# Expanding latents by three fp32r passes instead of fp32 matmuls in an eight-core decoder layer, with the page work and the loads around it rearranged

### Which function is being tuned?

```python
def decompress(latent, lw):
    kv = (latent @ lw['w_kvb']).reshape(*latent.shape[:-1], H_A, NOPE_DIM + V_DIM)
    return rmsnorm(kv[..., :NOPE_DIM], lw['g_kn']), kv[..., NOPE_DIM:]

def mla_prompt(q_nope, q_rope, latent, k_rope, lw):
    k_nope, v = decompress(latent, lw)          # 512 prompt tokens
    ...                                          # causal softmax(q.k) v, 8 heads
def mla_sample(...):
    lat = concatenate([cache_latent[layer, page_table].reshape(past, KV_LORA), lat_n])   # 16 pages of 128
    kr = concatenate([cache_krope[layer, page_table].reshape(past, ROPE_DIM), kr_n])
    k_nope, v = decompress(lat, lw)
    ...                                          # masked softmax(q.k) v
# layer: project_mixers (RMS norm, input projection, rotary) -> group A, group B (dilated window)
#        -> RMS norms, output projection -> SwiGLU feed-forward (1024 -> 2816 -> 1024) -> gated input embedding
```

### Which lines change?

The prompt's latents are split into `latHi` and `latLo`, and `decompress` multiplies them in three fp32r passes, for the values by a new split piece `wvt`, for the keys by the `wkHi` and `wkLo` that the pages already use. Pages 0 to 7 (`pt0`) are gathered into the ring slot of `cr0`, ahead of `wvt`. The first halves of pages 0, 1 and 2 are put among the small matmuls, and the key tile `kn3` behind `qx`. `cv0` is loaded into the slot of `wvt`; two of the eight copies are issued behind `g0_0` and `u0_0` instead of `wkt`. ScalarE and VectorE split the last three pieces of this stretch by halves, at other pages, and VectorE's order around the key norms is changed.

```diff
 PIECES += [(f"qb{i}", 2 * QL, True) for i in range(3)]
-PIECES += [("wkv", 2048, False)] + [(f"ck{i}", 2 * NW * P, False) for i in range(2)] + [("wkt", 1024, False)]
-PIECES += [(f"pt{i}", 2048, True) for i in range(2)]
+PIECES += [("pt0", 2048, True), ("wvt", 1024, True)] + [(f"ck{i}", 2 * NW * P, False) for i in range(2)] + [("wkt", 1024, False)]
+PIECES += [("pt1", 2048, True)]
 PIECES += [(f"cv{i}", 4 * 512 - 512 * i, False) for i in range(2)] + [(f"wo{i}", 2048, True) for i in (2, 3, 0, 1)]
...
-GATES = {"pt0": (None, "kT3", "va0", "va1", "va2", "va3", "kn0", "kn1"), "pt1": ("ex2", "S2", "kn2", "kn3", "qx", "qA1", "sw0", "sw1"),
+GATES = {"pt0": (None, "kT1", "kT3", "qb1", "va0", "va1", "va2", "va3"), "pt1": ("ex2", "S2", "kn2", "kn3", "qx", "qA1", "sw0", "sw1"),
          "pl0": [f"pb{i}" for i in range(8)], "pl1": [f"pb{i}" for i in range(8, 16)]}
...
-COPIES = {"qs0": 3, "wkt": 3, "cv0": 1, "cv1": 1}
+COPIES = {"qs0": 3, "wkt": 1, "cv0": 1, "cv1": 1, "g0_0": 1, "u0_0": 1}
 WEIGHTS = [n for n, _, split in PIECES if split]
+WEIGHTS.remove("wvt")
+WEIGHTS.insert(WEIGHTS.index("pt0"), "wvt")
...
 for name in RINGED:
+    if name == "cv0":
+        slots.insert(4, slots.pop(0))
     if name == "g0_0":
...
 ROT = 6
+AHEAD = 3
+LATER = ("pt1", "wo2", "wo3")
+HI_STEPS = (3, 4, 6, 7, 9, 11)
+LO_STEPS = (4, 5, 7, 8, 10, 11)
 UNITS = [f"ks{t}" for t in range(5)] + [f"lk{t}" for t in range(5)] + [f"vs{t}" for t in range(5)] + ["cq0", "cq1", "qs"]
 UNITS += ["cqT", "lT0", "lT1", "lTn", "kTn", "kT0", "kT1", "qb0", "qb1", "kT2", "kT3", "qsT", "ex1", "va0", "va1", "S0", "va2", "va3", "S1", "T0"]
-UNITS += ["kn0", "kn1", "T1", "ex0", "ex2", "S2", "kn2", "kn3", "qx", "T2", "S3", "qA0", "qA1", "sw0", "sw1"]
-UNITS += ["qa", "rp0", "rp1", "rp2", "rp3", "nw", "T3"]
+UNITS += ["kn0", "kn1", "T1", "ex0", "ex2", "S2", "kn2", "qx", "kn3", "T2", "S3", "qA0", "qA1", "pa0", "sw0", "sw1"]
+UNITS += ["pa1", "qa", "pa2", "rp0", "rp1", "rp2", "rp3", "nw", "T3"]
...
 for i in range(NPG):
-    UNITS += [f"pa{i}", f"pb{i}"] + PAGE_STEPS.get(i, [])
+    UNITS += ([f"pa{i}"] if i >= AHEAD else []) + [f"pb{i}"] + PAGE_STEPS.get(i, [])
 UNITS += ["pan", "pbn", "S6", "S7", "sB", "woB0", "mT0", "mB0", "oAl", "T6", "den0", "T7", "oAT", "sA", "wo0", "wo1", "fT0", "g0", "fT1", "u0"]
...
-ENDS = {"ks1": "ks4", "lk1": "lk4", "cq1": "cq0", "cr0": "cq1", "qs1": "qs", "vs1": "vs4", "qb2": "qb1", "wkv": "kn3", "wkt": "qa",
+ENDS = {"ks1": "ks4", "lk1": "lk4", "cq1": "cq0", "cr0": "cq1", "qs1": "qs", "vs1": "vs4", "qb2": "qb1", "wvt": "va3", "wkt": "qa",
         "ck1": "sw1", "pt0": "pb7", "pt1": "pb15", "cv1": "oB", "pl1": "oAl", "wo1": "wo1", "pp0": "pp1", "pg3": "pg1"}
...
         kA = at("kA", [P, NT, H, QK], o_x + 6144 * 4)
-        latT = at("latT", [P, KC, SEQ], o_x + 9216 * 4)
+        latHi, latLo = (at(n, [P, KC, SEQ], o, F32R) for n, o in (("latHi", o_x + 9216 * 4), ("latLo", o_x)))
         out, sg = at("out", [P, D], o_x + 4096 * 4), at("sg", [P, 2, 512], o_x + 5120 * 4)
...
         hidLo = at("hidLo", [P, DFF // P, RQ], o_kS, F32R)
-        knSq = at("knSq", [P, NT, W], o_kS)
+        knSq = at("knSq", [P, NT, W], o_x + 2048 * 4)
         OnB = at("OnB", [P, W], o_kS + 3 * W * 4)
...
         w_hi, w_lo, used = sem("weights_hi"), sem("weights_lo"), sem("piece_used")
-        x_hi, x_lo = sem("x_hi"), sem("x_lo")
+        x_hi, x_lo, lat_hi = sem("x_hi"), sem("x_lo"), sem("latents_hi")
         full, free = [sem(f"bank_full{i}") for i in range(8)], [sem(f"bank_free{i}") for i in range(8)]
...
+            def hi_first(name):
+                wait_piece(act, name)
+                wait_used(act, hi_after[name])
+                act.activation(high(name, 0, PIECE // 2), raw(name, 0, PIECE // 2), ACT.Copy)
+            def hi_second(name):
+                next(weights)
+                act.activation(high(name, PIECE // 2, PIECE // 2), raw(name, PIECE // 2, PIECE // 2), ACT.Copy).then_inc(w_hi, 1)
             weights = iter(WEIGHTS[1:])
...
                 wait_full(act, f"lT{c}")
-                act.activation(latT[:, c, :], B(f"lT{c}")[:, :], ACT.Copy).then_inc(free[bank(f"lT{c}")], 1)
+                act.activation(latHi[:, c, :], B(f"lT{c}")[:, :], ACT.Copy).then_inc(lat_hi, 1)
             wait_full(act, "lTn")
...
             window_keys((0, 1))
+            window_keys((2,))
+            next_hi()
+            window_keys((3,))
...
                 act.activation(qS[0:RQ, i * HP:(i + 1) * HP, :].rearrange("p h d -> p (h d)"), b, ACT.Copy).then_inc(free[bank(f"qb{i}")], 1)
-            window_keys((2, 3))
             wait_full(act, "qsT")
...
             exp(2)
-            latent_keys((2, 3))
+            latent_keys((2,))
+            next_hi()
             wait_full(act, "qx")
             act.activation(qX[:, :, :], B("qx")[:, 0:9 * HQ].rearrange("p (c n) -> p c n", c=9), ACT.Copy).then_inc(free[bank("qx")], 1)
+            latent_keys((3,))
             turned(2)
-            exp(3)
-            act.wait_ge(sums, summed("kn"))
-            rms_root("kn", nkn[:, :], nkn[:, :], NOPE)
             for i in range(2):
...
                                ACT.Copy).then_inc(free[bank(f"qA{i}")], 1)
-            next_hi()
+            def first_half(i):
+                rows = NEW if i == NPG else slice(0, P)
+                a = "pan" if i == NPG else f"pa{i}"
+                if i >= 3:
+                    act.wait_ge(pg_sum, i - 2)
+                wait_full(act, a)
+                act.activation(sqPage[rows, i % 3, 0:272], B(a)[rows, 0:272], ACT.Square).then_inc(free[bank(a)], 1)
+            first_half(0)
+            exp(3)
             for i, n in enumerate((512, NW * P - 512)):
...
                 act.activation(SW[:, i * 512:i * 512 + n], B(f"sw{i}")[:, 0:n], ACT.Copy).then_inc(free[bank(f"sw{i}")], 1)
+            first_half(1)
             wait_full(act, "qa")
             act.activation(wkHi[:, :, 512:], B("qa")[:, 0:KC * HQ].rearrange("p (c n) -> p c n", c=KC), ACT.Copy).then_inc(qa_hi, 1)
+            act.wait_ge(sums, summed("kn"))
+            rms_root("kn", nkn[:, :], nkn[:, :], NOPE)
+            first_half(2)
             act.wait_ge(set_, 5)
...
                 rows = NEW if i == NPG else slice(0, P)
-                a, b = ("pan", "pbn") if i == NPG else (f"pa{i}", f"pb{i}")
-                if i >= 3:
-                    act.wait_ge(pg_sum, i - 2)
-                wait_full(act, a)
-                act.activation(sqPage[rows, i % 3, 0:272], B(a)[rows, 0:272], ACT.Square).then_inc(free[bank(a)], 1)
+                b = "pbn" if i == NPG else f"pb{i}"
+                if i >= AHEAD:
+                    first_half(i)
                 wait_full(act, b)
...
                     act.activation(KTA[0:QK, hd, :], B(f"KT{hd}")[0:QK, :], ACT.Copy).then_inc(free[bank(f"KT{hd}")], 1)
-                if i in (4, 7, 9):
-                    next_hi()
+                if i in HI_STEPS:
+                    (hi_first, hi_second)[HI_STEPS.index(i) % 2](LATER[HI_STEPS.index(i) // 2])
                 if i == 6:
...
                     ins.then_inc(used, 1)
-            window_keys_turned((2, 3))
+                if i == 0:
+                    window_keys_turned((2, 3))
...
-            wkv = ring[:, slot("wkv"), :].rearrange("p (z c n) -> p z c n", z=2, c=KC)
             def decompress(kind, tiles):
...
-                z = ("kn", "va").index(kind)
                 for t in tiles:
...
                     for c in range(KC):
-                        ins = mm(b[:, :], latT[:, c, t * P:(t + 1) * P], wkv[:, z, c, :], start=(c == 0), stop=(c == KC - 1))
+                        hi, lo = latHi[:, c, t * P:(t + 1) * P], latLo[:, c, t * P:(t + 1) * P]
+                        if kind == "va":
+                            ins = passes(b[:, :], hi, lo, "wvt", c * W, W, c == 0, c == KC - 1)
+                        else:
+                            mm(b[:, :], hi, wkHi[:, c, 0:W], start=(c == 0), stop=False)
+                            mm(b[:, :], lo, wkHi[:, c, 0:W], start=False, stop=False)
+                            ins = mm(b[:, :], hi, wkLo[:, c, 0:W], start=False, stop=(c == KC - 1))
                     end(f"{kind}{t}", ins)
...
             end("ex1", mm(begin("ex1")[0:HQ, :], rep, qsS[0:RQ, :], start=True, stop=True))
-            wait_piece(pe, "wkv")
+            wait_weights("wvt")
             for c in range(KC):
...
             turned(0)
+            pe.wait_ge(wk_lo, 1)
             decompress("kn", (0, 1))
...
             scores(2)
-            decompress("kn", (2, 3))
+            decompress("kn", (2,))
             values(1)
...
             end("qx", turn(b[:, 8 * HQ:9 * HQ], QR4[:, :, :].rearrange("p a r -> p (a r)")))
+            decompress("kn", (3,))
             turned(2)
...
                 end(f"qA{i}", ins)
+            def page_half(i, z):
+                unit = "ab"[z]
+                unit = f"p{unit}n" if i == NPG else f"p{unit}{i}"
+                rows = slice(0, RQ if i == NPG else P)
```

(81 more changed lines are left out.)

### What did one profiled run look like?

The page is one execution under the profiler, slowest core; times in us unless marked ns, Lnnn a source line. Parts: engine busy times, 40 slices in busy tenths (PEclk is TensorE's granted clock), DMA queues, the critical chain, the costliest instruction groups (busy, mean ns, idle before and its releaser), DMA issues.

```text
span 332.0 us, 4484 instructions; the slowest of 8 cores (329.4 to 332.0 us)
## 1 busy us (share of the span) xinstructions
PE 304.3 (92%) x1766; PEld 216.8 (65%) x1766; DVE 219.1 (66%) x252; ACT 210.4 (63%) x304; POOL 43.2 (13%) x54
## 2 busy tenths in 40 slices
PE   0899999999999999789879988899999999999992
PEld 0688899888888344589666846555556668555550
DVE  0660349961568725723676769687998897996774
ACT  2656589432786664736874575869587667984471
POOL 0000140000013345313354301000000000000000
PEclk9999999999999999959999999999999999999998
DMA  6999995899898999999966776799999999999101
GB/s 155 327 319 288 288 318 210 177 147 246 221 320 239 155 172 271 226 251 269 296 220 233 256 244 231 224 351 317 322 354 320 339 341 337 346 335 342 67 0 34
DMA packets 14805, 83.88 MB, mean 253 GB/s; under 512 B 2487, under 2 KB 2500, under 8 KB 7232
## 3 DMA queue, kind: packets, MB, share of 16 engines
q1 hardware_dynamic: 12528, 78.14, 77.2%
q0 software_dynamic: 1968, 5.16, 6.1%
q10 hardware_dynamic: 288, 0.28, 0.7%
HBM read 82.95 MB, written 9.01 MB: 277 GB/s over the span
## 4 chain that ended last, share of the span: by engine, by line
PE 65%; DVE 12%; ACT 7%; DMA 7%; SPq 5%; issue 4%; DVEq 0%; ACTq 0%
PE ps L803 16%; PE ps L805 15%; PE ps L804 15%; DMA ring<-in_wst 7%; PE ps L934 4%; PE ps L793 3%; DVE ringLo L1334 3%; PE ps L1035 2%; PE ps L1037 2%; PE ps L1036 2%; ACT ringHi L486 2%; ACT moreHi L486 1%; SPq L415 1%; SPq L412 1%; PE ps L902 1%
## 5 line engine op out<-in xcount | busy, mean ns | idle before, releaser
L1334 DVE TENSOR_TENSOR ringLo<-ring,ringHi 128x2048 fp32r<-128x2048 f32 (+2 forms) x27 | 58.2, 2158 | 23.5 <-ACT ringHi L486 23.5
L803 PE MATMUL ps<-ringHi,xHi 128*128 128x512 f32 (+2 forms) x144 | 52.8, 367 | 10.8 <-DVE ringLo L1363 9.7
L486 ACT ACTIVATE ringHi<-ring 128x2048 fp32r<-128x2048 f32 (+2 forms) x27 | 48.7, 1808 | 15.3 <-PE ps L805 10.2
L804 PE MATMUL ps<-ringHi,xLo 128*128 128x512 f32 (+2 forms) x144 | 52.4, 364 | 0.0
L805 PE MATMUL ps<-ringLo,xHi 128*128 128x512 f32 (+2 forms) x144 | 52.2, 363 | 0.0
L803 PEld LDWEIGHTS ps<-ringHi,xHi 128*128 128x128 f32 x144 | 27.7, 192 | 15.3 <-DVE ringLo L1363 9.7
L805 PEld LDWEIGHTS ps<-ringLo,xHi 128*128 128x128 f32 x144 | 27.7, 192 | 4.0
L804 PEld LDWEIGHTS ps<-ringHi,xLo 128*128 128x128 f32 x144 | 27.7, 192 | 3.9
L1334 DVE TENSOR_TENSOR ringLo<-ring,moreHi 128x2048 fp32r<-128x2048 f32 x12 | 27.4, 2286 | 3.3 <-ACT moreHi L486 3.3
L805 PE MATMUL ps<-ringLo,fHi 128*68 128x512 f32 (+1 forms) x68 | 25.9, 380 | 0.0
L1334 DVE TENSOR_TENSOR moreLo<-more,ringHi 128x2048 fp32r<-128x2048 f32 x10 | 22.6, 2286 | 4.1 <-ACT ringHi L486 4.1
(11 more groups left out here) (324 smaller groups left out, 612.9 us busy)
## 6 DMA issues: line engine op xcount, KB each, us to landing
ring<-in_wst SPq DMA_DIRECT2D x34, 1024.0 KB, 9.7
more<-in_wst SPq DMA_DIRECT2D x14, 1024.0 KB, 9.0
out_o_ck<-in_ck SPq DMA_DIRECT2D x4, 1022.0 KB, 18.4
out_o_cv<-in_cv SPq DMA_DIRECT2D x4, 1022.0 KB, 20.8
ring<-in_wst SPq DMA_DIRECT2D x5, 768.0 KB, 7.0
xt<-in_xtok SPq DMA_DIRECT2D x4, 512.0 KB, 20.4
xRaw<-in_xT SPq DMA_DIRECT2D x3, 640.0 KB, 13.2
ring<-in_wst SPq DMA_DIRECT2D x2, 896.0 KB, 7.2
```

Source lines behind the costliest of these rows:

```text
L486: act.activation(high(name, 0, n), raw(name, 0, n), ACT.Copy).then_inc(w_hi, 1)
L803: mm(out, hi, wpart(name, 0, c0, n), start=first, stop=False)
L804: mm(out, lo, wpart(name, 0, c0, n), start=False, stop=False)
L1334: v.tensor_tensor(low(name, 0, n), raw(name, 0, n), high(name, 0, n).bitcast(F32), ALU.subtract).then_inc(w_lo, 1)
```

### What were the times without the change?

| | before |
|---|---|
| median of 3 runs | 333.58 us |
| the profiled execution's own time | 333.77 us |
| its span, slowest core (core 7) | 332.0 us |
| spans of the eight cores | 329.4 to 332.0 us |
| PE / DVE / ACT busy | 304.3 / 219.1 / 210.4 us |
| mean of one VectorE split (`low` in L1334), most of 2048 columns | 2.158 us |
| PE's share of the chain that ended last | 65% |

### Faster or slower?

The edit hardly moved the run time (-0.49%).

The changed kernel takes 333.08 us against 333.77 us before (medians of 20 executions each); the ratio is 0.9951, 95% interval 0.9929 to 0.9973, so it is about 0.5%, 1.6 us, faster. The forecast was 6 us. In some executions cores are late at a lower granted clock, so ratios and means leave out those with a die over 1% late or a time over 1.5% above the kernel's fastest, and of the kernels with all gathers open, where cores 4 to 7 were late in every execution, only cores 0 to 3 are used. The metric is the slowest core, and the cores no longer agree.

A forecast was written before the change was run, and what follows sets the result against it. TensorE was taken as the limit around the change, with DMA engines nearly full. Terms 3.1 + 2.3 + 2 + 1 - 1.5 = 6.9 us, less 0.9 us for feed-forward, gave 327.6 us, range 323.8 to 332.0.

The forecast's parts named there:

- the two copies have room there: Two copies moved into the stretch with a DMA share of 0.66 to 0.69 were said to fit; no separate size.
- VectorE's added work: Ahead of the window query's norms: two latent remainders and the wvt split, roughly 2.3 us more, charged at 1.5 us.
- The three passes: Latent expansion on TensorE: fp32r passes replace fp32, eight tiles in 11.3 us instead of about 14.4, saving 3.1 us.
- The holes and the clock: Around the first pages: waits of 1.95 and 0.87 us mostly close, 2.3 us; slow-clock work behind them saves 2 us.
- The waits between 160 and 172 us: Splitting copies by halves should close perhaps 1 us of these waits.
- The charge for the feed-forward part: Feed-forward part, DMA at 1.00: some head start may be lost if weights arrive no sooner; 0.9 us taken off.

The follow-up runs named there:

- all gathers open: Changed kernel with the gates of pt0, pl0 and pl1 opened, so their gathers issue at once; cores 0 to 3 took 326.0 and 325.7 us in the mean.

### Why the forecast of 6 us came out at 1.6 us

The main cause is that the change put two small gathers on the path, each issued behind bulk transfers and landing late. Together they cost the slowest of four cores 3 to 3.5 us.

**What went wrong most: a term that the sum did not have.** The forecast took the first page halves as work that is ready to fill holes. Putting three of them ahead of the small matmuls brought the moment at which TensorE comes to the gathered pages from 142.7 to 133.7 us on the slowest core, and these pages come by eight small gathers that share the DMA engines with megabyte loads and copies. On that core the last gather was issued at 119.4 us and landed 13.56 us later; TensorE idled 3.7 us and had half clock for 6.8 us. Before, the last of these gathers was issued at 123.0 us and its pages were wanted by ScalarE at 137.0 us, so that 14 us lay between; in the changed kernel ScalarE wanted them at 130.1 us, 10.6 us after the issue. With the eight gathers issued one behind the other, the last at 111.8 us on that core, no core of the profiled execution waited for them, the mean core took 326.2 us instead of 327.3 and the kernel 0.9918 of the time before instead of 0.9951 (the intervals overlap). With two megabyte copies put back in front of them, all cores waited 5.5 to 6.5 us and it took 1.0087. So the change put a transfer of unsure landing on the path, and that made the slowest core of the profiled execution.

**The second gather, and a step that was wrong: "the two copies have room there".** The change moved two copies to 165 to 178 us, where I had read a DMA share of 0.66 as room. The room was there in bytes, but the last gathers of the cached latents, issued at 181 to 186 us, then took 10.0 to 12.3 us to land. With the copies moved away from there they landed in 4.8 to 6.1 us, and the stretch from the latent values to the feed-forward part is 16.7 us on all cores, against 17.1 to 18.6 us on seven of eight with them.

**What the two gathers cost together.** With all gathers issued early, cores 0 to 3 took 326.0 and 325.7 us in the mean and the slowest of them 327.1 and 326.7 us; in the changed kernel the same cores took 327.9 and 330.2 us, in the kernel before 330.5 and 331.8 us. So the two gathers took about 2 us from the mean core and 3 to 3.5 us from the slowest of four, and without them the slowest gains about 4.6 us of the 6 forecast. That kernel had its other four cores late in every execution, for a reason that is open. A second kernel, measured on all eight cores, says the same up to the feed-forward part: with the gathers of pages 0 to 7 issued early and the two copies issued later still, the slowest core began that part at 209.7 us, against 214.8 us in the changed kernel and 215.0 us before. Beyond it, that kernel lost the gain again to late weights.

**Which of the two makes the slow cores is not settled by the profiled execution.** Beyond it there are cores of 330.1 to 334.5 us with a granted clock under 0.975, lower than on any of the profiled cores but cores 4 to 7 of the kernels with all gathers open. They stand in 7 of 20 executions of the changed kernel, in 2 of 10 with the gathers of pages 0 to 7 issued early, in 3 of 10 without page halves ahead, and in 1 of 4 with the split of `wvt` later. They stand in none of 5 with those gathers early and the copies out of the latents' way, in none of 4 with the copies back at their old place, where the pages' gathers were late on every core and the latents' on none, and in none of 22 on cores 0 to 3 with all gathers early. So they go with the second gather rather than with the first. No kept trace holds such a core, so what it waits for is not shown.

**VectorE's added work: right direction, half the size, and mostly by another way.** I charged 1.5 us because VectorE must make the latents' remainders and split `wvt` before the window query's norms. The stretch from the query projection to the matmul that repeats the window queries grew by 2.3 to 3.6 us (9.9 to 11.1 us against 7.5), and TensorE waits 0.70 us more ahead of it. Two of its three waits, 0.70 and 1.14 us, are for PSUM banks: those of the two query units are now freed by VectorE's remainders, and not by ScalarE's copies, and the second remainder stands behind a split of a weight piece (1.67 us). The sum had no term for a bank. The third, 0.77 us, is for the norms. The chain of waits of core 0, changed kernel:

```profile
98.56 0.61 DVE latLo L1491
...
99.31 0.36 PE ps L835
...
103.93 1.06 ACT ringHi L494
105.01 1.23 DVE ringLo L1382
...
108.78 0.47 PE ps L825 x4
```

VectorE starts no norm until ScalarE's split of `wvt` (1.06 us) and its own (1.23 us) are done. I had counted VectorE's busy time and left out the wait for the other engine. With the split put behind the norms the third wait was gone and the stretch 0.5 to 1.0 us shorter; the two waits for banks stayed. Where the clock fell at about 102 us as well, the stretch is 1.1 to 1.3 us longer.

**The three passes: right sign, a third too large.** Forecast 3.1 us for eight tiles, from 0.24 us a pass. With the fp32 expansion put back into the kernel with all gathers open, its cores took 2.3 us more. Two tiles stand in 2.95 us and not 2.8, since the first pass of a group takes 0.43 us, so TensorE needs 2.65 us less for all eight. Of these 0.55 us come back as a wait ahead of the first page half: the expansion is done sooner, and VectorE's split of the pages is not (core 0):

```profile
129.88 2.32 DVE L1382 TENSOR_TENSOR ringLo<-ring,ringHi 128x2048 fp32r<-128x2048 f32 x1 [2.09 <-ACT ringHi L494]
```

It ends at 132.20 us, and the first page half starts at 132.30 us.

**The holes and the clock: nearly the forecast size, but little of it by the page halves.** The waits of 1.95 and 0.87 us of the kernel before are gone, and with them the half clock behind them, on five of eight cores. Two of the other three had the late gather, and the third waited 0.95 us for ScalarE at the same place as before, with its gather in time. From the matmul that repeats the window queries to the first score of group A the five take 45.1 to 45.7 us against 50.4 to 51.8 us before; less the 2.1 us of the passes this is about 3.8 us in the mean, where 4.3 us were forecast. With the three page halves back behind the small matmuls, and all else as changed, the stretch took 45.1 to 47.7 us, so that about 3.2 of the 3.8 us came without them. The forecast said that the halves fill the holes; the holes were closed for the most part by the rest of the change, of which no run takes the parts asunder. That the term came near its size is in this respect luck.

**The waits between 160 and 172 us: larger than forecast.** 1 us was counted for the splits by halves; the stretch from the first score of group A to the window values went from 16.7 us (18.1 on one core) to 14.3 us. No run puts the splits back, so that the halves did it is not shown. On the slowest core, this is what brought back the time lost at 133 us: it reached the score 1.9 us later than before and the window values 0.4 us earlier.

**The charge for the feed-forward part did not arise in that form.** 0.9 us were taken off for weights that might come late; from the first feed-forward matmul on the cores take 117 us before and after. The limit is near, though: with the two copies issued in that part the kernel was 0.9% slower than before.

The Trainium skill, in "DMA: Bandwidth & Descriptors", section "Queues, rings and completion order", says that each DMA engine takes turns between the queues that have work, a whole packet at a time. The rows here agree in that a gather of another queue still lands while bulk traffic runs, but up to 13.56 us after its issue, against a median of 4.7 us for this kernel's 16 gathers of `pt0` and `pt1` on core 7; which packets went first no row here shows.

### What carries over to other kernels?

Before moving work forward into holes, ask by when its data has landed, on the latest core and with what else is in flight: a free DMA share says that bytes fit, not that a small gather issued behind bulk transfers is in time. Issue the small ones first. Where the metric is the slowest of several cores, read the spread of their spans as well as the median: here the mean core gained 2.8 us and the metric 1.6 us. Also take the moved work out again alone: what it was to fill may have been closed by the rest of the change.

### What did the runs show of the hardware?

The page of the changed kernel gives 4.7 us from issue to landing in the median for the page gathers of core 7, and single gathers of pages or latents took 10.8 to 13.56 us in the same execution. With two copies of 1 MB back in front of them, the last page gather took 15.8 to 16.4 us on cores 4 to 7; with two copies moved away, the last latent gather took 4.8 to 6.1 us. A TensorE wait of 3.7 us went with 6.8 us at 1.2 GHz, granted clock 0.5 (core 7), and one of 0.65 us at the same place with none (core 1), so that a late transfer costs more than its wait: core 7 came to the rotary scores 35.4 us behind `ex1`, core 1 29.8 us. On core 2 a wait of 0.95 us, 7 us later, went with 6.8 us at 1.2 GHz as well.
